# A decoder layer on eight cores: the order of the first third, the pool projection's place, and the softmax denominators

### What is the reference?

```python
x += 1/2 * SwiGLU_1(RMSNorm(x))              # 1024 -> 2 x 2816 -> 1024
z  = RMSNorm(x) @ W_mix_in                   # columns: pool | cb | cc | ch, 512 each
d  = mean over the last 2/4/8/16 tokens of a, minus a     # a = pool columns, 4 groups of 128
p  = einsum('btgc,gcd->btgd', d, pool_w) * pool_scale
c  = cb * causal_conv3(cc * ch)
x += concat(p, c) @ W_mix_out
q  = RMSNorm(x) @ W_xq                       # 4 heads of 256
x += (softmax(q @ K.T / 16) @ V) @ W_xo      # 256 memory tokens; the new K, V are outputs too
x += 1/2 * SwiGLU_2(RMSNorm(x))
y  = RMSNorm(x)
```

### What was edited?

Three parts. The first third of the first FFN goes by cells (weight block, chunk) in the order of `CELLS`; the first two cells take all four units together, k by k, the first two blocks arrive in contiguous halves, and the loads of x and of blocks are queued in a new order. The pool's four matrices, scaled by `pool_scale`, are multiplied into the upper half of W_mix_out in SBUF: eight matmuls of 512 columns and eight ScalarE copies in place of twenty projections and twenty copies, and VectorE writes the pool's means straight to where the output projection reads. VectorE adds a head's two chunks of exponentials, and one matmul with ones is left for the denominator.

```diff
+CELLS = [(0, 0), (0, 1), (1, 0), (1, 1), (0, 2), (1, 2), (2, 0), (2, 1), (2, 2)] + [(b, s) for s in (3, 4) for b in range(3)]
+SUMS = {(0, 0): 1, (1, 0): 2, (1, 2): 3, (2, 1): 4}
+def first_steps():
+    yield ("sq", "f1", 0)
+    yield ("nrm", "f1", 0)
+    for cell in CELLS:
+        if cell in SUMS:
+            yield ("sq", "f1", SUMS[cell])
+        if cell == (2, 3):
+            yield ("kvsq",)
+        if cell == (0, 4):
+            yield ("kvn",)
+        yield ("cell",) + cell
+        if cell == (0, 0):
+            yield ("nrm", "f1", 1)
+        yield ("gate",) + cell
...
+        if cell in SUMS and cell != (0, 0):
+            yield ("nrm", "f1", SUMS[cell])
...
+            if (s, i) == (4, 3):
+                yield ("wp", 0, 0)
...
-            if s or i:
-                yield ("pc",) + ((s, i - 1) if i else (s - 1, 3))
     for step in out_steps("mo", "xq", ORDER_A):
         yield step
-        if step == ("mo", 0, 3):
-            yield ("pc", 4, 3)
+        if step == ("mo", 0, 1):
+            yield ("wp", 1, 0)
...
         def ones_sum(key, n):
-            b = take(("nrm",) + key, act_ln)
+            b = ps[banks.take(pe, 0, act_ln, ("nrm",) + key)] if key == ("f1", 1) else take(("nrm",) + key, act_ln)
...
+        def wide_cell(s):
+            keys = [("gu"[u % 2], 1, 0, u // 2, s) for u in range(4)]
+            bs = [take(key, dve_out if u % 2 else act_out) for u, key in enumerate(keys)]
+            n = NS[s]
+            for k in range(8):
+                if k == 0:
+                    pe.wait_ge(wh_in[0], "half")
+                elif k == 4:
+                    pe.wait_ge(w_in[0], 0)
+                if k % 2 == 0:
+                    pe.wait_ge(h_made, ("f1", s, k // 2))
+                for u in range(4):
+                    ins = t.matmul(bs[u][:, 0:n], lhsT=wsl[0][:, k * 512 + u * 128:k * 512 + (u + 1) * 128],
+                                   rhs=hT[:, k, C0[s]:C0[s] + n], start=(k == 0), stop=(k == 7))
+                    if k == 7:
+                        ins.then_inc(*group.mark(keys[u]))
+        def cell(bi, s):
+            for u in range(4):
+                unit(("gu"[u % 2], 1, 0, bi * 2 + u // 2, s), dve_out if u % 2 else act_out, B_IN[1, 0, bi], u * 128, hT, s, ("f1", s))
...
-        def pool_proj(s, g):
-            b = take(("pc", s, g), act_out)
-            pe.wait_ge(poolw_in, "poolw")
-            pe.wait_ge(mixed, ("pool", s, g))
-            t.matmul(b[:, 0:NS[s]], lhsT=poolw[:, g * 128:(g + 1) * 128], rhs=DT[g % 2][:, 0:NS[s]], start=True,
-                     stop=True).then_inc(*group.mark(("pc", s, g)))
+        def pool_weights(cb):
+            blk = B_AT["mo"][cb]
+            pe.wait_ge(w_in[blk % 4], blk)
+            pe.wait_ge(act_copy, ("pw", 3))
+            for g in range(4):
+                b = take(("wp", cb, g), act_out)
+                t.matmul(b[:, :], lhsT=poolw[:, g * 128:(g + 1) * 128], rhs=wsl[blk % 4][:, g * 512:(g + 1) * 512], start=True,
+                         stop=True).then_inc(*group.mark(("wp", cb, g)))
...
-                    pe.wait_ge(act_out, ("pc", s, 3))
+                    pe.wait_ge(act_out, ("wp", i // 4, 3))
+                    pe.wait_ge(mixed, ("pool", s, 3))
                     pe.wait_ge(dve_out, ("cb", s, 3))
                     unit(step, dve_out, mo[i // 4], (i % 4) * 128, U, s)
...
-            pe.wait_ge(act_out, ("sc", s, h, 1))
-            for mc in range(2):
-                ins = t.matmul(b[:, 0:n], lhsT=ones1[:], rhs=E[:, mc, 0:n], start=(mc == 0), stop=(mc == 1))
-            ins.then_inc(*group.mark(key))
+            pe.wait_ge(E_added, (s, h))
+            t.matmul(b[:, 0:n], lhsT=ones1[:], rhs=Esum[:, 0:n], start=True, stop=True).then_inc(*group.mark(key))
...
+            act.wait_ge(st_in, "states")
+            for g in range(4):
+                a.activation(out=poolw[:, g * 128:(g + 1) * 128], in_=poolf[:, g, :], func=AF.Copy,
+                             scale=psc[:, g:g + 1]).then_inc(*act_copy.mark(("pw", g)))
...
-                    if s >= 3:
-                        act.wait_ge(st_st, "states")
-                    copy_out(U[:, i, C0[s]:C0[s] + NS[s]], bank(step)[:, 0:NS[s]], step, scale=psc[:, i:i + 1])
+                elif kind == "wp":
+                    blk = B_AT["mo"][s]
+                    for g in range(4):
+                        copy_out(wsl[blk % 4][:, g * 512:(g + 1) * 512], bank(("wp", s, g))[:, :], ("wp", s, g))
...
-            d = DT[g % 2]
+            if s >= 3:
+                dve.wait_ge(st_st, "states")
+            d = U[:, g, C0[s]:C0[s] + NS[s]]
...
+                elif kind == "sc":
+                    _, s, h = step
+                    n = 288 if s == 0 else 440
+                    E = E_of(s, h)
+                    dve.wait_ge(act_out, ("sc", s, h, 1))
+                    if last:
+                        dve.wait_ge(group, last[-1])
+                    last.append(("dn", s, h))
+                    v.tensor_tensor(out=Esum[:, 0:n], in0=E[:, 0, 0:n], in1=E[:, 1, 0:n], op=ALU.add).then_inc(*E_added.mark((s, h)))
...
-        half = [ap.rearrange("p (k c) -> p k c", k=8) for ap in (wsl[0][:, :], wts_d[0:128, :])]
-        g.dma_start(out=half[0][:, :, 0:256], in_=half[1][:, :, 0:256]).then_inc(*w0_in.mark("half"))
-        pool.wait_ge(x_in[0, 1], (0, 1))
-        g.dma_start(out=half[0][:, :, 256:512], in_=half[1][:, :, 256:512]).then_inc(*w_in[0].mark(0))
-        sent[0] = 1
-        pool.wait_ge(x_in[3, 1], (3, 1))
-        fetch(1)
-        pool.wait_ge(x_in[4, 3], (4, 3))
+        for b in range(2):
+            pool.wait_ge(x_in[b, 1], (b, 1))
+            g.dma_start(out=wsl[b][:, 0:2048], in_=wts_d[b * 128:(b + 1) * 128, 0:2048]).then_inc(*wh_in[b].mark("half"))
+            g.dma_start(out=wsl[b][:, 2048:4096], in_=wts_d[b * 128:(b + 1) * 128, 2048:4096]).then_inc(*w_in[b].mark(b))
+        sent[0] = 2
+        pool.wait_ge(x_in[2, 1], (2, 1))
+        fetch(2)
+        pool.wait_ge(x_in[4, 1], (4, 1))
         fetch(3)
-        g.dma_start(out=poolw[:], in_=pool_w[:, :]).then_inc(*poolw_in.mark("poolw"))
...
         for i in range(5):
-            if i == 1:
-                sp.wait_ge(w0_in, "half")
-            elif i == 2:
-                sp.wait_ge(w_in[0], 0)
+            if i == 3:
+                sp.wait_ge(w_in[2], 2)
             for q in range(4):
+                if i in (1, 2) and q == 0:
+                    sp.wait_ge(wh_in[i - 1], "half")
+                elif i in (1, 2) and q == 2:
+                    sp.wait_ge(w_in[i - 1], i - 1)
                 o_, i_, _ = x_part(i, 2 * q, 2 * q + 2)
                 s.dma_start(out=o_, in_=i_).then_inc(*x_in[i, q].mark((i, q)))
-        sp.wait_ge(w_in[1], 1)
         s.dma_start(out=memT, in_=mem_d.rearrange("p (k m) -> p k m", k=8)).then_inc(*mem_in.mark("mem"))
+        for o_, i_ in ((psc[:], psc_d[:, :]), (cw[:], cw_d[:, :]), (invc[:], c_invc[:, :])):
+            s.dma_start(out=o_, in_=i_).then_inc(*init_in.mark("init"))
...
-        "pool_w": f(f(inp["pool_w"][0]).transpose(1, 0, 2).reshape(128, 512)),
+        "pool_w": f(f(inp["pool_w"][0]).transpose(2, 0, 1).reshape(128, 512)),
```

More of the change, by code:

```diff
@@ L93, in ffn_steps @@
     for ti, (j0, kh) in enumerate(THIRDS):
[L94 to L109, removed]
+        if f == 1 and ti == 0:
+            for step in first_steps():
+                yield step
+        else:
+            for bi in range(kh // 2):
+                for i, s in enumerate(order):
+                    for u in range(4):
+                        yield ("in", ti, bi, s, u)
+                    if f == 2 and (ti, bi, i) == (0, 0, 0):
+                        yield ("nrm", "f2", 0)
         if ti < 2:
@@ L343, in build_program @@
     Y = [sq32[:, 0:450], sq32[:, 450:900]]
-    DT = [sqf[:, 1800:2240], sqf[:, 2240:2680]]
     poolh, convh = U32[:, 0:4, 208:448], U32[:, 4:8, 208:240]
+    Esum = poolw[:, 0:440]
+    poolf = U32[:, 4:8, 240:368]
     nps, ncs = U32[:, 0:4, 648:888], U32[:, 4:8, 648:680]
@@ L371, in build_program @@
     folded = Tally(sem("dve_squares_added"))
+    E_added = Tally(sem("dve_exps_added"))
     act_ln = Tally(sem("act_ln_done"))
@@ L380, in build_program @@
     init_in = Tally(sem("dma_init"), 16)
-    poolw_in = Tally(sem("dma_poolw"), 16)
     w_in = [Tally(sem(f"dma_w{i}"), 16) for i in range(4)]
     x_in = {(i, q): Tally(sem(f"dma_x{i}_{q}"), 16) for i in range(5) for q in range(4)}
-    w0_in = Tally(sem("dma_w0_half"), 16)
+    wh_in = [Tally(sem(f"dma_w{i}_half"), 16) for i in range(2)]
+    gains_in = Tally(sem("dma_gains"), 16)
     mem_in = Tally(sem("dma_mem"), 16)
@@ L391, in build_program @@
     y_st = Tally(sem("dma_y_out"), 16)
-    tallies = [group, act_out, dve_out, sq_made, folded, act_ln, rstd_made, h_made, act_copy, dve_step, mixed, const_made, kv_made,
-               init_in, poolw_in, w0_in, mem_in, st_in, kv_st, st_st, y_st] + w_in + list(x_in.values()) + k_in + v_in
```

(57 more changed lines are left out.)

### Where does the old version spend its time?

The page is one execution under the profiler, slowest core; times in us unless marked ns, Lnnn a source line. Parts: engine busy times, 40 slices in busy tenths (PEclk is TensorE's granted clock), DMA queues, the critical chain, the costliest instruction groups (busy, mean ns, idle before and its releaser), DMA issues.

```text
span 1400.0 us, 21591 instructions; the slowest of 8 cores (1395.4 to 1400.0 us)
## 1 busy us (share of the span) xinstructions
PE 1362.2 (97%) x7912; PEld 731.8 (52%) x7912; DVE 597.1 (43%) x1091; ACT 377.2 (27%) x725; POOL 44.4 (3%) x86
## 2 busy tenths in 40 slices
PE   4999999999999999999999999999999999999997
PEld 1455555555555555555555555555555555555555
DVE  2623522234212278877782247732432224322267
ACT  4631021100111134444334545411001110011133
POOL 0000000000000000000001111000000000000000
PEclk9999999999999999999999999999999999999999
DMA  9822072210811303002714788311131120311014
GB/s 212 191 44 41 15 136 44 47 31 1 151 30 31 60 18 61 17 1 53 131 31 86 127 148 139 69 24 30 31 60 31 31 42 20 61 31 31 1 81 176
DMA packets 23285, 89.76 MB, mean 64 GB/s; under 512 B 3856, under 2 KB 9104, under 8 KB 17296
## 3 DMA queue, kind: packets, MB, share of 16 engines
q0 software_dynamic: 13600, 66.20, 27.4%
q1 hardware_dynamic: 9008, 22.12, 4.8%
q10 hardware_dynamic: 576, 0.07, 0.0%
HBM read 142.97 MB, written 11.60 MB: 110 GB/s over the span
## 4 chain that ended last, share of the span: by engine, by line
PE 87%; DVE 5%; DMA 3%; ACT 3%; issue 3%; DVEq 0%; SPq 0%; ACTq 0%; POOLq 0%
PE ps L457 82%; DVE hT L829 1%; DMA Z<-cv 1%; ACT sq L641 1%; DMA wsl<-wts 1%; DVE xT L829 1%; PE ps L561 1%; PE ps L550 1%; DVE xT L861 1%; DMA xT<-x 1%; PE ps L475 0%; PE ps L486 0%; PE ps L542 0%; PE ps L437 0%; PE ps L592 0%
## 5 line engine op out<-in xcount | busy, mean ns | idle before, releaser
L457 PE MATMUL ps<-hT,wsl 128*128 128x440 bf16 (+1 forms) x4800 | 898.2, 348 | 4.4 <-DVE hT L829 4.3
L457 PEld LDWEIGHTS ps<-hT,wsl 128*128 128x128 bf16 x4800 | 469.1, 98 | 419.9 <-issue 13.4
L457 PE MATMUL ps<-U,wsl 128*128 128x440 bf16 (+2 forms) x2144 | 386.0, 342 | 0.0
L913 DVE TENSOR_TENSOR U<-ps,sg 128x440 bf16<-128x440 f32 (+1 forms) x220 | 133.9, 611 | 476.8 <-PE ps L457 476.2
L457 PEld LDWEIGHTS ps<-U,wsl 128*128 128x128 bf16 x2144 | 208.7, 98 | 174.2
L688 ACT ACTIVATE sg<-ps 128x440 f32<-128x440 f32 (+1 forms) x220 | 117.2, 534 | 598.1 <-PE ps L457 594.3
L861 DVE SCALAR_TENSOR_TENSOR xT<-ps,xT 128x440 f32<-128x440 f32 (+2 forms) x248 | 144.4, 594 | 128.4 <-PE ps L457 127.4
L829 DVE SCALAR_TENSOR_TENSOR hT<-xT,gains_sb,rstd 128x440 bf16<-128x440 f32 (+1 forms) x160 | 95.2, 665 | 60.1 <-ACT rstd L658 60.1
L641 ACT ACTIVATE sq<-xT 128x880 bf16<-128x880 f32 (+2 forms) x104 | 90.0, 895 | 104.9 <-DVE xT L861 57.9
L1101 POOL DMA_DIRECT2D wsl<-wts x47 | 24.9, 531 | 1084.3 <-PE ps L457 901.4
L869 DVE TENSOR_TENSOR xT<-ps,xT 128x440 f32<-128x440 f32 (+1 forms) x80 | 46.0, 603 | 14.2 <-PE ps L457 13.7
(11 more groups left out here) (68 smaller groups left out, 362.0 us busy)
## 6 DMA issues: line engine op xcount, KB each, us to landing
wsl<-wts POOLq DMA_DIRECT2D x43, 1024.0 KB, 9.7
Z<-ck POOLq DMA_DIRECT2D x16, 512.0 KB, 6.5
Z<-cv POOLq DMA_DIRECT2D x16, 512.0 KB, 9.3
xT<-x SPq DMA_DIRECT2D x16, 440.0 KB, 12.6
y<-xT SPq DMA_DIRECT2D x8, 880.0 KB, 3.5
wsl<-wts POOLq DMA_DIRECT2D x4, 768.0 KB, 8.0
xT<-x SPq DMA_DIRECT2D x4, 416.0 KB, 7.0
wsl<-wts POOLq DMA_DIRECT2D x2, 512.0 KB, 12.8
```

Of the source, the lines that this page charges most:

```text
L457: ins = t.matmul(b[:, 0:n], lhsT=wsl[blk % 4][:, k * 512 + col:k * 512 + col + 128], rhs=rhs[:, k, C0[s]:C0[s] + n], start=(k == 0), stop= ...
L913: v.tensor_tensor(out=U[:, jl, c0:c0 + n], in0=bank(key)[:, 0:n], in1=sg[sgs.index.get(key, 0)][:, 0:n], op=ALU.mult).then_inc(*dve_out.ma ...
```

### How fast was the old version?

| | |
|---|---|
| measured time, median | 1401.94 us |
| profiled execution, its own time | 1401.33 us |
| its span, slowest of 8 cores | 1400.0 us (1395.4 to 1400.0) |
| TensorE matmul busy | 1362.2 us (97%) |
| VectorE busy | 597.1 us (43%) |
| ScalarE busy | 377.2 us (27%) |
| granted TensorE clock, cores' means | 0.995 to 0.998 |
| chain that ended last | PE 87%, DVE 5%, DMA 3%, ACT 3%, issue 3% |

### Faster or slower?

New time over old: 0.9932, so faster.

The changed kernel took 1392.02 us (median) against 1401.86 us for the kernel before beside it: a ratio of 0.9932, 95% interval 0.9913 to 0.9952. The ratio is taken over the fast runs alone, without one of the kernel before of 1671.51 us, and so is not quite the quotient of the medians. The medians differ by 9.8 us: the time lies inside the predicted range, and the gain is a little over half of the 17.5 us that the prediction summed up.

The account below looks back on a forecast made before the run. TensorE was taken to set the end, busy for 97% of the span. Start 11.5, pool 2.5 and denominators 3.5 summed to 17.5 us saved, giving 1384.5 us, 8 in 10 between 1377 and 1393.

Parts of the forecast that it names:

- What bounds the kernel: Whole kernel: TensorE sets the end, busy 97% of the span; what leaves its queue or stops standing there counts.
- The start: First third of the first FFN: 31 us lost before, 18 after the reordering; gain 11 to 13 us.
- two blocks by two chunks: Start, after the second chunk's bubble: this work covers the later arrivals.
- These four cells: Start: cells four deep finished near 47 us, with 152 matmuls, 29 us of work and 18 lost.
- the earliest product: Start: x's first chunk lands some 4 us sooner without weights beside it, and the first product (17.94 us) with it.
- a gap of some 3 us: Start: a bubble of some 3 us stays where the second chunk's root and scaling follow its sum directly.
- The pool: Pool projection: twenty projections leave (3.8 us, about 1 us of waits), eight matmuls come (1.8 us); gain 2 to 3 us.
- The 1 us of stall: Pool: the copies fit beside two units of TensorE, perhaps with 1 us of stall.
- The denominators: Attention: twenty of forty matmuls leave, about 3.5 us; sums made a head ahead on VectorE, so little comes back.
- The way to a slower kernel: Start and pool: norm sums behind late arrivals, output blocks late; cost 20 us, end 1405 us; slower by over 2%: 0.02.

Follow-up runs that it names:

- the start alone: The changed kernel with the pool projection and denominators taken back to the kernel before; the reordered start stays. 1394.29 us against 1401.49 us, ratio 0.9947.
- start and pool: The changed kernel with the denominators put back to two matmuls with ones, VectorE adding nothing. 1391.07 us against 1401.49 us, ratio 0.9927.

### Why was the prediction right on the direction and too large?

The change has three parts: the first third by cells in the order in which chunks and weight blocks arrive, the pool's matrices multiplied into the output weights, and VectorE adding a head's two chunks of exponentials. It took 9.8 us off, where 17.5 us had been summed up (1384.5 us forecast, 1392.02 us measured). The main cause of the gain is the reordered start: alone it took the kernel from 1401.49 to 1394.29 us.

**What bounds the kernel.** That TensorE's queue sets the end, and that only what leaves it or stops standing in it counts, held: the page's chain is 90% TensorE after, and the stages account for the gain: 11.3 us earlier at the closing sums and 10.9 us at the end on the mean of the cores, 10.5 us in the slowest one's span, 9.8 us as timed. The range reached to 1393 us, so the result stayed 1 us inside it by the width of the range, and not because the terms were right: two of the three were some 8 us too high together.

**The start, forecast at 11 to 13 us, gave about 7.** The mechanism was right: products began earlier, and two blocks by two chunks covered the later arrivals, whose sums ran without waiting. These four cells, of 32 matmuls each, were put done near 47 us; on the slowest core they were done at 51.8 us. The term was mis-sized in two places. First, the earliest product was put some 4 us before 17.94 us, since x's first chunk comes without weights beside it; on the slowest core it came at 16.65 us, and on the mean of the cores at 15.82 us, 2.6 us sooner than before. The chunk's last squares were done 2.6 us sooner, not 4 (at 11.54 us against 14.09 us), and on the slowest core the product then waited for the first weights, which are now asked for only at 8.87 us, behind the first half of x's chunk (on four of the other cores it waited for the scaling; the earliest core began at 14.78 us). Second, a gap of some 3 us was set aside before the second cell, and it came (2.87 us), but nothing for slower matmuls behind it. The granted clock fell in that gap and averaged 0.68 over the cell, whose 32 matmuls took 8.82 us instead of 6.1. With fourteen idle-filling matmuls in the gap they took 6.11 us, and the first output product came 1.4 us earlier on the mean of the cores. The Trainium skill, page "TensorE: Matmul & The Clock Gate", Part 1, section "What's actually happening", says that the throttled clock is the default and that activity releases it; the trace agrees, with 1.2 GHz (0.50) granted from 29 to 35 us, from inside the idle stretch of 2.87 us that ended at 30.04 us, and 2.4 GHz again from 36 us, in a cell that kept TensorE busy throughout.

**The pool, forecast at 2 to 3 us, gave a little more: 3.4 us by stage (the mixer took 184.6 us with the start alone and 181.2 us with the pool's part added) and 3.2 us by the medians.** Twenty matmuls left and eight came as priced, about 2 us, and a wait of 1.19 us for VectorE went with the projections. The 1 us of stall set aside for the copies did not come.

**The denominators, forecast at 3.5 us, gave nothing that can be measured.** This is the step that failed: that the sums would be made a head ahead, on a VectorE with room, with little coming back. Twenty matmuls did leave. With the old denominators put back the kernel took 1391.07 us, no longer than the changed one. VectorE is busy 43% of the time, but its queue is in order, and the last head's sum stands behind eight scalings of 4.79 us: TensorE waited 1.99 us for it; the first head's sum (0.82 us in place of 0.40) and a score product that waits for VectorE (1.29 us in place of 0.80) cost some 0.9 us more, while old waits of 0.96 us went. Of the 3.5 us, 1.6 us would be left by these; 1.1 us is (attention on core 0 took 177.24 us with the old denominators and 176.14 us with the new), and only where the clock stays up. Another 0.35 us goes in the second FFN, where one sum waits longer on every core and did not when the last head's denominator was put back. Behind the 1.99 us the granted clock fell on five cores of eight, where forty matmuls took 7.93 to 8.76 us instead of 7.59, and attention took 177.36 to 178.17 us there, 176.12 to 176.83 us on the other three (the highest of each with a sample's values some 0.6 us late). With the wait filled by ten useless matmuls the forty took 7.59 us on every core and the kernel 1390.79 us. With only the last head's sum put back, the wait went, but its remainder of 0.72 and 0.43 us still brought the clock down on four cores, and the time was 1391.39 us.

**The way to a slower kernel** that had been named, sums of later chunks held up by late arrivals and output blocks late for the pool's products, did not happen: of those sums only the second chunk's waited, 0.51 us on the slowest core and up to 1.6 us on the others, and the pool's products stood with 0.0 us of idle time.

### What carries over to other kernels?

Price a hand-over to another engine by its place in that engine's queue, not by the engine's busy share: look for the longest run of instructions that can stand ahead of it, and ask which result TensorE will want during that run. On an engine whose clock follows its activity, price a wait with the slower matmuls that can come behind it, at the start of a kernel too. And when several changes come together, read the gain by stages from a few landmarks on every core; the end time alone would have hidden that one part gave back what it saved.

### What did the hardware show that had not been expected?

- The same program with the same wait behaves differently from core to core: behind 1.99 us of waiting the forty matmuls took 7.59 us on three cores of the changed kernel and 7.93 to 8.76 us on five; with filler at the start alone and the same wait they took 7.59 us on one core and 7.99 to 9.27 us on seven. Behind the gap of 2.87 or 2.88 us at the start the clock was down on every core of the changed kernel, and stayed at 1.00 on one core of the kernel with the old denominators.
- Much shorter waits can do it. With waits of 0.72 and 0.43 us between small matmuls of 8 and 32 columns the forty took 9.27 or 9.28 us on four cores of eight; with 0.53 or 0.54 and 0.43 to 0.53 us, they took 7.59 us on all 24 cores of three profiles (the kernel before, the start alone, start and pool). What tips it is not settled.
- The clock column is not the whole story at the very start: from 16.65 us products of 416 columns followed each other every 0.35 us, which is that many columns at 1.2 GHz, while the column for that stretch shows 1.00.
